# Bias rows, modulation rows and their spreading: from GpSimd's instruction stream to the queue of the weights

## The chip, the cores and the metric

The kernel runs on one core of one Trainium2 chip. The metric is the device time of one execution in microseconds (us); lower is better. Three runs of the kernel before took 854.05, 855.12 and 859.59 us; their median is 855.12 us. The profile shows one more execution of the same program, with a span of 851.9 us from its first instruction to its last.

The engines are named as the profile names them: PE is TensorE's matrix multiplies (PEld its weight loads), DVE is VectorE, ACT is ScalarE, POOL is GpSimd, SP is SyncE. SP computes nothing: it issues the transfers (DMAs) of the weights, in one hand-written order, on one DMA queue (q1 in the profile). POOL's transfers go by another queue (q0), ACT's by a third (q10).

## The reference, cut to what matters

Two groups of 128 tokens with 1024 channels (a prompt and a sample) go through one layer: modulated layer norm, a wide input projection, three token mixers, gates, an output projection, then a mixture of 64 experts of which each token takes 8, with one shared expert.

```python
mod = jax.nn.silu(cond) @ w_ada + b_ada
sh1, sc1, g1, sh2, sc2, g2 = [m[:, None, :] for m in jnp.split(mod, 6, axis=-1)]
h = _layer_norm(x) * (1.0 + sc1) + sh1
u = h @ w_in
...
a, s_final = _hgrn2_branch(uq, ui, uff, ufb, ug, lb, hgrn_norm, s0)
...
gates = jax.nn.sigmoid(ugate + b_gate).reshape(bsz, T, N_BRANCHES, D_MODEL)
merged = (gates[:, :, 0] * (a @ w_proj_hgrn) + gates[:, :, 1] * (f @ w_proj_fourier)
          + gates[:, :, 2] * (cv @ w_proj_conv))
x = _layer_norm(ALPHA * x + g1 * (merged @ w_out), ln1_g, ln1_b)
h = _layer_norm(x) * (1.0 + sc2) + sh2
ffn = _moe(h, w_router, b_router, w_exp_gate, w_exp_up, w_exp_down, w_sh_gate, w_sh_up, w_sh_down)
x = _layer_norm(ALPHA * x + g2 * ffn, ln2_g, ln2_b)
```

Three things of it meet in the change: `b_ada`, added to the modulation; `b_gate`, added to the gates' products; and the gated scan inside `_hgrn2_branch`, whose scores the kernel makes from keys and queries scaled by decays.

## The kernel before, in words

**Weights.** The dense weights come in chunks of 2 MB into a ring of three slots (`CHUNKS`, `ring_slot`). SP's program walks `CHUNKS` in order: for chunk n it waits until chunk n-3 has been used up (`chunk_used`, counted by PE), and issues the chunk's transfer (`weights`). In the middle of the list the chunks alternate: ("in", 6), ("ada", 4), ("in", 7), ("ada", 5) and so on up to ("in", 12), where ("in", c) is a block of 512 columns of `w_in` and ("ada", c) one of `w_ada`. An "in" chunk gives two products, (c, 0) and (c, 1); an "ada" chunk gives one short product, one row of modulation per token group.

**Scan steps.** Fourteen scan steps (7 levels for each token group) and two closing ones are woven between the products by `schedule`: two steps after (c, 0), one after (c, 1), from ("in", 5, 0) on. A step goes through four engines: DVE makes two differences, ACT exponentiates them, DVE scales the queries (`lev_q`), POOL multiplies the keys (`lev_k`, two multiplies a step), and PE multiplies both (L1662) into scores. PE's stream is fixed: product, then the steps due, then the next product.

**The rows of bias and modulation.** The modulation's columns 4 to 11 (eight rows) are used along the free axis of all 128 partitions, so each row takes a way round: DVE adds the bias row `b_ada_sb` to PE's product (`modulation_row`, L1139 and L1141) into `mod_row`; the row is stored to DRAM (`store_row`, L750) into `mod_dram`; when two rows of 512 are there they are read back to all partitions (`spread`, L761). The gates' bias rows `b_gate_sb` (256 KB each, the same row for all partitions, L790) have one home, so the next is loaded when DVE has added the last one (L1296). All of that, and the loads of `b_ada_sb` (L754), is issued by POOL. POOL's program follows the same `schedule`, steps first, so that the transfers and their waits stand between the multiplies of the keys, in the order in which the schedule names them.

**The experts.** After router and sorting, PE goes through sets of experts: gather tokens, up product (L1908), hidden values, down product (L1939), scatter back. Each expert's up weights (2 MB) and down weights (1 MB) come by SP's queue into six homes each; a home is loaded again when the set that used it is done (`up_done`, `y_done`). Before the second turn of this loop PE waits for `mod_stored`, that is for all eight stored rows, since the experts' buffers lie where `mod_row` lay:

```python
for m in mod_stored:
    pe.wait_ge(m, 16 * len(ADA_ROWS) // 2)
for j in range(1, TURNS):
```

The functions that the diff touches follow.

## Time and profile before

| what | value |
|---|---|
| three runs | 854.05, 855.12, 859.59 us |
| span of the profiled execution | 851.9 us |
| PE busy | 769.6 us (90%) |
| DVE busy | 280.2 us (33%) |
| ACT busy | 148.3 us (17%) |
| POOL busy | 39.3 us (5%), 60 instructions |
| DMA q1 (SP) | 272.20 MB, 80.2% of 16 engines' span |
| DMA q0 (POOL) | 4.79 MB, 1.7% |

The 3.2 us between the span and the median of the runs lie before the first and after the last instruction, or in the difference between executions. An engine's busy share is an average over stages: what limits the mixer (up to about 300 us) need not be what limits the experts (from about 357 us). POOL's busy time holds no waits, and no transfer that it issues counts as busy.

### The profile page before, as it was taken

What the parts mean: (1) busy time and instruction counts of PE and PEld (TensorE: products, weight loads), DVE (VectorE), ACT (ScalarE), POOL (GpSimd) and SP (SyncE); (2) the same over time, 40 slices, a digit from 0 to 9 for tenths busy, and PEclk for the clock granted to TensorE, in tenths of its full rate; (3) what the DMA queues carried; (4) which work ended last, traced back from release to release, by engine and by line L of the source; (5) the groups of instructions that cost most, each with busy time, mean ns of one, the idle gap of its engine ahead of it and who ended that gap; (6) DMA issues with size and microseconds to landing.
All of it is one profiled execution on the core that took longest, in us unless ns stands there. A gap on an engine that the chain in (4) does not pass through costs nothing.

```text
span 851.9 us, 11091 instructions
## 1 busy us (share of the span) xinstructions
PE 769.6 (90%) x4311; PEld 411.3 (48%) x4311; DVE 280.2 (33%) x614; ACT 148.3 (17%) x262; POOL 39.3 (5%) x60
## 2 busy tenths in 40 slices
PE   3899999988999998999999886989999998989874
PEld 2587486443554444955534342554555352533432
DVE  3121656853621539532222121222221221212016
ACT  1133232110312012301111010111121110111103
POOL 0000032323010000000000000000000000000000
PEclk9999999999999999999999998999999999989998
DMA  9975244656675288989899999999999999999981
GB/s 333 389 244 192 104 147 168 230 199 227 231 272 208 102 307 334 385 336 422 337 422 419 422 421 420 422 420 420 421 421 420 421 421 420 422 420 420 421 338 50
DMA packets 66132, 279.56 MB, mean 328 GB/s; under 512 B 6896, under 2 KB 8960, under 8 KB 41248
## 3 DMA queue, kind: packets, MB, share of 16 engines
q1 hardware_dynamic: 62592, 272.20, 80.2%
q0 software_dynamic: 1856, 4.79, 1.7%
q10 hardware_dynamic: 1632, 1.87, 0.7%
q8 instruction: 35, 0.57, 0.3%
q14 instruction: 17, 0.14, 0.0%
HBM read 277.23 MB, written 1.61 MB: 327 GB/s over the span
## 4 chain that ended last, share of the span: by engine, by line
PE 57%; DMA 25%; issue 7%; DVE 3%; SPq 2%; POOL 2%; ACT 2%; PEld 1%; PEldq 1%; DVEq 0%; ACTq 0%; POOLq 0%
PE bank L1908 18%; DMA up_homes<-in_w_exp_up 12%; DMA up_extra<-in_w_exp_up 9%; PE bank L1646 9%; PE bank L1939 5%; PE bank L1639 5%; PE bank L1891 3%; PE bank L1785 3%; PE bank L1959 3%; POOL lev_k L776 2%; PE bank L1607 2%; PE bank L1812 2%; DMA up_homes<-in_w_ada 1%; DMA up_homes<-in_w_sh_up 1%; PE bank L1591 1%
## 5 line engine op out<-in xcount | busy, mean ns | idle before, releaser
L1908 PE MATMUL bank<-up_homes,x_g 128*32 128x512 f32 (+2 forms) x1072 | 201.7, 620 | 24.8 <-DMA up_extra<-in_w_exp_up 13.8
L1908 PEld LDWEIGHTS bank<-up_homes,x_g 128*32 128x32 f32 (+2 forms) x1072 | 61.5, 122 | 123.4 <-issue 122.2
L1646 PE MATMUL bank<-up_homes,down_homes 128*128 128x512 f32 x256 | 112.5, 594 | 1.7 <-issue 1.7
L1939 PE MATMUL bank<-down_homes,hid_t 128*32 128x512 f32 (+2 forms) x584 | 91.0, 595 | 1.4 <-DMA down_homes<-in_w_exp_down 0.7
L1908 PE MATMUL bank<-up_extra,x_g 128*32 128x512 f32 (+1 forms) x288 | 85.2, 636 | 4.2 <-DMA up_homes<-in_w_exp_up 4.2
L1646 PEld LDWEIGHTS bank<-up_homes,down_homes 128*128 128x128 f32 x256 | 47.6, 190 | 61.5 <-issue 61.5
L1466 DVE TENSOR_TENSOR y_lo<-bank,y_hi 128x512 fp32r<-128x512 f32 x52 | 33.8, 686 | 104.0 <-ACT y_hi L989 104.0
L1456 DVE SCALAR_TENSOR_TENSOR hid<-silu_g,slot_gate,bank 128x256 f32<-128x256 f32 x26 | 12.5, 480 | 164.9 <-ACT silu_g L994 164.9
L1639 PE MATMUL bank<-down_homes,up_homes 128*128 128x256 f32 x224 | 49.3, 380 | 0.6 <-issue 0.6
L1959 PE MATMUL bank<-y_hi,put_back 128*128 128x512 f32 x108 | 44.6, 413 | 5.2 <-DVE y_lo L1466 3.4
L1939 PEld LDWEIGHTS bank<-down_homes,hid_t 128*32 128x32 f32 (+2 forms) x584 | 25.2, 115 | 47.6 <-issue 47.6
L1639 PEld LDWEIGHTS bank<-down_homes,up_homes 128*128 128x128 f32 x224 | 42.2, 190 | 6.9 <-issue 1.4
L1891 PE MATMUL bank<-pick,h_hi 128*128 128x256 f32 x208 | 44.1, 293 | 0.2 <-DVE sel L1424 0.2
L994 ACT ACTIVATE silu_g<-bank 128x256 f32<-128x256 f32 x26 | 10.0, 385 | 187.8 <-PE bank L1908 187.8
L1959 PE MATMUL bank<-y_lo,put_back 128*128 128x512 f32 x108 | 42.4, 393 | 0.0
L1891 PE MATMUL bank<-pick,h_lo 128*128 128x256 f32 x208 | 41.7, 282 | 0.0
L1939 PE MATMUL bank<-down_extra,hid_t 128*32 128x512 f32 (+2 forms) x96 | 39.9, 595 | 0.0
L1439 DVE COPY x_g<-bank 128x512 f32<-128x512 f32 x26 | 18.0, 692 | 49.5 <-PE bank L1891 49.5
L1004 ACT ACTIVATE hid_t<-bank 128x256 f32<-128x256 f32 x26 | 10.0, 384 | 135.7 <-PE bank L1931 135.6
L1908 PEld LDWEIGHTS bank<-up_extra,x_g 128*32 128x32 f32 (+1 forms) x288 | 21.9, 119 | 22.4 <-issue 22.0
L1891 PEld LDWEIGHTS bank<-pick,h_hi 128*128 128x128 f32 x208 | 31.9, 190 | 0.9 <-issue 0.4
L1891 PEld LDWEIGHTS bank<-pick,h_lo 128*128 128x128 f32 x208 | 32.1, 189 | 0.0
(278 smaller groups left out, 821.0 us busy)
## 6 DMA issues: line engine op xcount, KB each, us to landing
up_homes<-in_w_exp_gate SPq DMA_DIRECT2D x53, 1024.0 KB, 21.4
up_homes<-in_w_exp_up SPq DMA_DIRECT2D x53, 1024.0 KB, 23.8
down_homes<-in_w_exp_down SPq DMA_DIRECT2D x53, 1024.0 KB, 24.2
up_homes<-in_w_ada SPq DMA_DIRECT2D x12, 2048.0 KB, 9.4
up_homes<-in_w_in SPq DMA_DIRECT2D x12, 2048.0 KB, 9.3
up_extra<-in_w_exp_gate SPq DMA_DIRECT2D x11, 1024.0 KB, 22.0
up_extra<-in_w_exp_up SPq DMA_DIRECT2D x11, 1024.0 KB, 25.8
down_extra<-in_w_exp_down SPq DMA_DIRECT2D x11, 1024.0 KB, 24.2
```

The source lines that it names most:

```text
L776: nc.gpsimd.tensor_tensor(own(lev_k[:, at % 2]), own(kgate[:, d, :, tok(g)]), own(lev_e[:, at % 2]), ALU.mult).then_inc(k_ready, 1)
L1439: nc.vector.tensor_copy(x_g[:, 2 * p:2 * p + 2, :], y_bank[1][:, :].rearrange("p (k s) -> p k s", k=2)).then_inc(x_dve_ready, 1)
L1466: nc.vector.tensor_tensor(y_lo[:, h, :], y_bank[h][:, :], y_hi[:, h, :].bitcast(F32), ALU.subtract).then_inc(y_lo_ready, 1)
L1607: ins = mm(out[:, a * TOK:(a + 1) * TOK], w[:, k, ct * P:(ct + 1) * P], h_t[:, k, :], start=k == 0 and a == 0, stop=k == KD - 1 and a == 1)
L1639: ins = mm(halves[:, a], w[:, k, ct * P:(ct + 1) * P], h_t[:, k, :], start=k == 0, stop=k == KD - 1)
L1646: ins = mm(out[:, :], h_t[:, k, tok(h)], w[:, k, :], start=k == 0, stop=k == KD - 1)
L1785: ins = mm(out[:, :], left[:, k, tok(g)], right[:, k, cols], start=k == 0, stop=k == n_k - 1)
L1812: ins = mm(rotating(("shared", f))[:, b * TOK + g * P:b * TOK + (g + 1) * P], w_up[0][:, b, k, f * P:(f + 1) * P], h_t[:, k, tok(g)], star ...
L1891: ins = mm(y_bank[p % 2][:, u * SETS * QUAD:(u + 1) * SETS * QUAD], part[:, g, 2 * p + u, :], pick[:, g].rearrange("p i s -> p (i s)"), st ...
L1908: yield mm(gu_bank[slots, :].rearrange("p (b n) -> p b n", b=2), x_g[:, k, st * QUAD + slots.start:st * QUAD + slots.stop], w[i][:, k], st ...
L1939: yield mm(y_bank[h][slots, :], hid_t[:, f, slots], w[i][:, f * D + h * BANK:f * D + (h + 1) * BANK], start=f == 0, stop=f == 1, **where)
L1959: yield mm(acc_bank[2 * g + h][:, :], put_back[:, st, g, :], y[:, h, :], start=False, stop=True, skip_group_check=True)
```

## The change: what it does

POOL keeps the key multiplies alone. The loads of `b_ada_sb` and `b_gate_sb`, the stores of `mod_row` and the three spreads are issued by SP, on the queue of the weights. `b_gate_sb` gets three homes instead of one, each with a semaphore of its own. Where they stand in SP's order: a bias row goes right behind the weights of its own chunk; row i is stored four chunks behind its own "ada" chunk (`STORE_LAG`); a spread is issued five chunks behind the chunk of its second row (`SPREAD_LAG`); the spread of `scale2` stands ahead of ("ada", 10), behind a wait for `merged_ready`; rows 6 and 7 are stored behind the first expert loads. POOL's drain, one of four that make up `mixer_done`, comes right behind the last keys.

```diff
+BIAS_HOMES = 3
+STORE_LAG, SPREAD_LAG = 4, 5
...
-        b_gate_sb = mix("b_gate_sb", [P, BANK])
+        b_gate_sb = mix("b_gate_sb", [P, BIAS_HOMES, BANK])
...
+            def load_bias(n):
+
+                if n >= 2:
+                    sp.wait_ge(*evacuated(("ada", ADA_ROWS[n - 2])))
+                c = ADA_ROWS[n]
+                sp.dma_start(b_ada_sb[:, n % 2, :], b_ada[:, c * BANK:(c + 1) * BANK].rearrange("a n -> (a n)").partition_broadcast(G)).then_inc(b_ada_in[n % 2], 16)
+
+            def load_gate_bias(c):
+
+                i = c - 7
+                if i >= BIAS_HOMES:
+                    sp.wait_ge(*evacuated(("in", c - BIAS_HOMES, 1)))
+                sp.dma_start(b_gate_sb[:, i % BIAS_HOMES, :], row(b_gate[0, i * BANK:(i + 1) * BANK])).then_inc(b_gate_in[i % BIAS_HOMES], 16)
+
+            def store_row(n):
+
+                sp.wait_ge(*evacuated(("ada", ADA_ROWS[n])))
+                sp.dma_start(mod_dram[:, n * BANK:(n + 1) * BANK], mod_row[:, n % 2, :]).then_inc(mod_stored[n % 2], 16)
+
+            def spread(v, dst):
+
+                for s in mod_stored:
+                    sp.wait_ge(s, 16 * (v + 1))
+                for g in range(G):
+                    sp.dma_start(dst[:, g, :], row(mod_dram[g, v * D:(v + 1) * D])).then_inc(mod_in[v], 16)
+
+            row_chunks = [CHUNK_NO[("ada", c)] for c in ADA_LATE]
+            row_at = {n + STORE_LAG: i for i, n in enumerate(row_chunks)}
+            spread_at = {row_chunks[2 * v + 1] + SPREAD_LAG: (v, dst) for v, dst in ((0, mod_a), (1, mod_b))}
...
+                if chunk == ("ada", ADA_LAST[0]):
+                    sp.wait_ge(merged_ready, 2 * G)
+                    spread(2, scale2)
                 weights(n, chunk)
+                if chunk[0] == "in" and chunk[1] >= 7:
+                    load_gate_bias(chunk[1])
+                if chunk[0] == "ada" and chunk[1] in ADA_ROWS:
+                    load_bias(ADA_ROWS.index(chunk[1]))
+                if n in row_at:
+                    store_row(row_at[n])
+                if n in spread_at:
+                    spread(*spread_at[n])
...
             downs([1, 2, 3])
+            store_row(len(ADA_LATE))
             sp.wait_ge(table_ready, 1)
...
             downs([first])
+            store_row(len(ADA_LATE) + 1)
...
-                elif at[0] == "ada":
-                    next_bias(late)
-                    store_row(late)
-                    if late == 2:
-                        spread(0, mod_a)
-                    if late == 4:
-                        spread(1, mod_b)
-                    late += 1
-                elif at[1] >= 7 and at[2] == 0:
-                    if at[1] > 7:
-                        pool.wait_ge(*evacuated(("in", at[1] - 1, 1)))
-                    c = at[1] - 7
-                    nc.gpsimd.dma_start(b_gate_sb[:, :], row(b_gate[0, c * BANK:(c + 1) * BANK])).then_inc(b_gate_in, 16)
-            pool.wait_ge(merged_ready, 2 * G)
-            spread(2, scale2)
             nc.gpsimd.drain().then_inc(mixer_done, 1)
-            next_bias(late)
-            for n in range(late, len(ADA_ROWS)):
-                store_row(n)
...
-                    dve.wait_ge(b_gate_in, 16 * (c - 6))
-                    nc.vector.tensor_tensor(gates[:, g, b, h * BANK:(h + 1) * BANK], rotating(at)[:, :], b_gate_sb[:, :],
+                    home = (c - 7) % BIAS_HOMES
+                    dve.wait_ge(b_gate_in[home], 16 * ((c - 7) // BIAS_HOMES + 1))
+                    nc.vector.tensor_tensor(gates[:, g, b, h * BANK:(h + 1) * BANK], rotating(at)[:, :], b_gate_sb[:, home, :],
```

The first place is POOL's stream at the scan steps 6 and 7, the first two behind the product ("ada", 4). Before, with the wait for DVE's evacuation of that product (`bank_free0`) in the stream:

```order
L776 TENSOR_TENSOR lev_k<-up_homes,lev_e 128x128x2
L754 DMA b_ada_sb<-in_b_ada 2x512
L750 DMA mod_dram<-mod_row 2x512 [waits bank_free0]
L776 TENSOR_TENSOR lev_k<-up_homes,lev_e 128x256 [waits scratch_ready,exp_ready]
L776 TENSOR_TENSOR lev_k<-up_homes,lev_e 128x256
L776 TENSOR_TENSOR lev_k<-up_homes,lev_e 128x4x64 [waits scratch_ready,exp_ready]
L776 TENSOR_TENSOR lev_k<-up_homes,lev_e 128x4x64
L790 DMA b_gate_sb<-in_b_gate 128x512
```

The same place of POOL's stream in the changed kernel:

```order
L794 TENSOR_TENSOR lev_k<-up_homes,lev_e 128x128x2
L794 TENSOR_TENSOR lev_k<-up_homes,lev_e 128x256 [waits scratch_ready,exp_ready]
L794 TENSOR_TENSOR lev_k<-up_homes,lev_e 128x256
L794 TENSOR_TENSOR lev_k<-up_homes,lev_e 128x4x64 [waits scratch_ready,exp_ready]
L794 TENSOR_TENSOR lev_k<-up_homes,lev_e 128x4x64
L794 TENSOR_TENSOR lev_k<-up_homes,lev_e 128x8x32 [waits scratch_ready,exp_ready]
```

The multiplies now wait only for the exponentials (`exp_ready`) and for PE's release of their buffer (`scratch_ready`); the three transfers and one wait have left the stream.

The second place is SP's stream in the expert stage, at the down load of the first set whose experts the router picks. Before:

```order
L619 DMA up_homes<-in_w_exp_up 128x2048
L624 TENSOR_LOAD load_expert [waits split_free]
L624 ISA x2
L667 ISA
L667 DMA down_homes<-in_w_exp_down 128x2048
L624 TENSOR_LOAD load_expert [waits up_done]
```

The same place of SP's stream in the changed kernel:

```order
L621 DMA up_homes<-in_w_exp_up 128x2048
L626 TENSOR_LOAD load_expert [waits split_free]
L626 ISA x2
L710 ISA
L710 DMA down_homes<-in_w_exp_down 128x2048
L645 DMA mod_dram<-mod_row 2x512 [waits bank_free2]
L626 TENSOR_LOAD load_expert [waits up_done]
```

The store of the last modulation row (`mod_dram<-mod_row`, row 7) stands behind that down load, on the same queue; before, POOL issued it on its own.

## Rows read from the trace of the kernel before

**Rows 1.** Windows, expert stage: busy us of each engine, granted clock, DMA share, GB/s.
```profile
405.00:410.00 5.00, 5.00 (x34) 2.30 (x28) 0.83 (x2) 0.39 (x1) 0.00 (x0) 1.00 0.23 66
410.00:430.00 20.00, 20.00 (x158) 9.99 (x154) 5.05 (x14) 2.94 (x6) 0.00 (x0) 1.00 1.01 425
```

**Rows 2.** Waits of the whole span: us in total, times, longest us.
```profile
POOL mod_dram L750 <- DVE mod_row L1141: 135.9, 8, 26.7
DVE down_homes L1296 <- DMA b_gate_sb<-in_b_gate: 39.7, 6, 9.0
...
PE bank L1662 <- POOL lev_k L776: 6.9, 9, 2.6
```

**Rows 3.** Timeline of PE, scan steps: start us, us, instruction, idle before and releaser.
```profile
124.64 7.07 PE L1639 MATMUL bank<-down_homes,up_homes 128*128 128x256 f32 x32
...
133.33 7.07 PE L1639 MATMUL bank<-down_homes,up_homes 128*128 128x256 f32 x32
...
141.72 1.90 PE L1619 MATMUL bank<-up_homes,cond_s 128*2 128x512 f32 x16
143.91 7.10 PE L1646 MATMUL bank<-up_homes,down_homes 128*128 128x512 f32 x16 [0.29 <-issue]
...
196.16 1.13 PE L1662 MATMUL bank<-lev_q,lev_k 128*128 128x128 f32 x8 [2.59 <-POOL lev_k L776]
...
207.06 1.90 PE L1619 MATMUL bank<-up_homes,cond_s 128*2 128x512 f32 x16
```

**Rows 4.** Timeline of POOL, the same stretch, same columns.
```profile
149.10 0.52 POOL L750 DMA_DIRECT2D mod_dram<-mod_row  x1 [13.54 <-DVE mod_row L1141]
149.63 3.00 POOL L776 TENSOR_TENSOR lev_k<-up_homes,lev_e 128x256 f32<-128x256 f32 x4
...
192.76 0.52 POOL L750 DMA_DIRECT2D mod_dram<-mod_row  x1 [9.20 <-DVE mod_row L1141]
...
194.38 3.22 POOL L776 TENSOR_TENSOR lev_k<-up_homes,lev_e 128x256 f32<-128x256 f32 x4
```

**Rows 5.** Timeline of ACT: the exponentials of step 13.
```profile
187.84 0.63 ACT L921 ACTIVATE lev_e<-lev_e 128x512 f32<-128x512 f32 x1 [2.10 <-DVE tmp L1199]
```

**Rows 6.** Timeline of SP's queue: start and us of each issue.
```profile
143.73 0.37 SPq L601 DMA_DIRECT2D up_homes<-in_w_in  x1
160.85 0.55 SPq L599 DMA_DIRECT2D up_homes<-in_w_ada  x1
...
296.33 0.55 SPq L599 DMA_DIRECT2D up_homes<-in_w_ada  x1
...
320.95 0.55 SPq L599 DMA_DIRECT2D up_homes<-in_w_ada  x1
...
376.05 0.33 SPq L667 DMA_DIRECT2D down_homes<-in_w_exp_down  x1
...
407.69 0.33 SPq L619 DMA_DIRECT2D up_homes<-in_w_exp_gate  x1
```

**Rows 7.** DMA issues of the whole span: count, KB each, median us to landing.
```profile
down_homes<-in_w_exp_down SPq DMA_DIRECT2D x53, 1024.0 KB, 24.2
up_homes<-in_w_ada SPq DMA_DIRECT2D x12, 2048.0 KB, 9.4
...
mod_dram<-mod_row POOLq DMA_DIRECT2D x8, 4.0 KB, 4.7
```

**Rows 8.** DMA issues between 4 and 5 us: each landing of its own.
```profile
up_homes<-in_w_ada SPq DMA_DIRECT2D x1, 2048.0 KB, 11.6
b_ada_rows<-in_b_ada SPq DMA_DIRECT2D x1, 8.0 KB, 11.1
```

**Rows 9.** DMA issue at 376.05 us: its own landing.
```profile
down_homes<-in_w_exp_down SPq DMA_DIRECT2D x1, 1024.0 KB, 14.7
```

**Rows 10.** Timeline of PE, before the second turn of the experts.
```profile
383.35 7.13 PE L2060 MATMUL bank<-down_homes,hid_sh 128*128 128x512 f32 x16
390.85 1.03 PE L1874 MATMUL bank<-sel,pick 128*128 128x5 f32 x8 [0.37 <-issue]
```

More of the change, by code:

```diff
@@ L480, in hybrid_layer @@
         mod_in = [sem(f"mod_in{n}") for n in range(4)]
-        b_gate_in = sem("b_gate_in")
+        b_gate_in = [sem(f"b_gate_in{n}") for n in range(BIAS_HOMES)]
         b_ada_rows_in, b_ada_turned, b_ada_t_ready = sem("b_ada_rows_in"), sem("b_ada_turned"), sem("b_ada_t_ready")
@@ L739, in _ @@
         def _(pool):
-            def next_bias(n):
-                if n + 1 < len(ADA_ROWS):
-                    if n >= 1:
-                        pool.wait_ge(*evacuated(("ada", ADA_ROWS[n - 1])))
-                    load_bias(n + 1)
-            def store_row(n):
-                pool.wait_ge(*evacuated(("ada", ADA_ROWS[n])))
-                nc.gpsimd.dma_start(mod_dram[:, n * BANK:(n + 1) * BANK], mod_row[:, n % 2, :]).then_inc(mod_stored[n % 2], 16)
-            def load_bias(n):
-                c = ADA_ROWS[n]
-                nc.gpsimd.dma_start(b_ada_sb[:, n % 2, :], b_ada[:, c * BANK:(c + 1) * BANK].rearrange("a n -> (a n)").partition_broadcast(G)).then_inc(b_ada_in[n % 2], 16)
-            def spread(v, dst):
-                for s in mod_stored:
-                    pool.wait_ge(s, 16 * (v + 1))
-                for g in range(G):
-                    nc.gpsimd.dma_start(dst[:, g, :], row(mod_dram[g, v * D:(v + 1) * D])).then_inc(mod_in[v], 16)
-            load_bias(0)
-            late = 0
             for what, at in schedule(True):
-                if what == "stage":
-                    continue
                 if what == "step":
```

## Prediction

> **What bounds the kernel now.** I read the windows of the expert stage first, because a change in the mixer is worth only what the later stages pass on. From 410 us on the DMA engines are busy without a gap (share 1.01, 425 GB/s), just before that they are nearly idle (share 0.23 from 405 to 410 us) [rows 1]. So the expert stage streams weights at full rate, and its end lies a fixed amount of bytes behind the moment at which the last gap closes. What closes it is an issue of SP at 407.69 us [rows 6], for a home that PE has just used up; up to there PE's own instructions follow one another. Whatever PE gains or loses before 407.69 us should therefore come out at the end, one for one.
>
> Second, the list of waits. PE waits for the keys of POOL nine times, 6.9 us in total; POOL waits for DVE's modulation rows 135.9 us, eight times; DVE waits for the gates' bias rows 39.7 us, six times [rows 2]. The three are one story, which the timelines tell: POOL sits at a store for 13.5 and 9.2 us until DVE has made the row, and its key multiplies come right behind [rows 4]. The exponentials that the second of those multiplies need were made at 187.84 us, the multiplies begin at 194.38 us [rows 4, 5], and PE, which reached the scores earlier, stood idle 2.59 us for them at 196.16 us [rows 3]. The keys were late because of what stood ahead of them in POOL's stream, not because of their operands.
>
> **The change part by part.** *Keys without transfers ahead of them.* What a woven group takes when nothing is late can be read at the first steps, where POOL has no store to wait for: a (c, 0) product with two steps 133.33 - 124.64 = 8.69 us, a (c, 1) product with one step 141.72 - 133.33 = 8.39 us, an "ada" product 143.91 - 141.72 = 2.19 us [rows 3]. From 143.91 to 207.06 us [rows 3] there are three of the first, three of the second and two of the third: 26.07 + 25.17 + 4.38 = 55.62 us without waits, and 63.15 us measured. The gain is 7.5 us. The other end of this term is the listed waits, 6.9 us [rows 2], which leave out the overlap that a late start breaks; I take 7.5, which is read from products that ran beside on-time keys. This asks that the operands of the keys stay early. Without the store ahead of it the last pair of keys could start at about 188.5 us, when its exponential ends [rows 5], and takes half of the 3.22 us of four multiplies [rows 4], 1.6 us, so it would be ready at about 190.1 us; PE asked for it 2.59 us before 196.16 us, at 193.6 us. The cover there is 3.5 us.
>
> *Gate bias rows on SP.* They now follow the weights of their own chunk and land before that chunk's product begins. DVE's 39.7 us of waits [rows 2] should go. I cost this at nothing for the end: PE waited for POOL's keys, and no wait of PE for a bank that DVE had not emptied is in the list. It makes DVE's differences for the next step earlier, which adds to the cover above.
>
> *Waits on SP.* SP stands still at every wait of a store or a spread, with the next weights queued behind it. Between two issues of weights SP has long pauses: 143.73 to 160.85 us [rows 6], 17 us, of which the transfer just issued takes about 9.4 us [rows 7]. A store finds its row made long before, since it stands four chunks behind. A spread waits for a store that was issued behind 2 MB of weights, so about 9.4 us and a few more, still less than 17 us. I cost it at nothing; if that cover is gone, the next weights come late by the excess. The spread of `scale2` makes ("ada", 10) wait for the last merged values and pushes it from 296.33 us by some 2.5 us; SP's next duty is at 320.95 us [rows 6], so nothing stands behind it. The 28 more issues (8 bias rows, 6 gate rows, 8 stores, 6 spreads) at 0.33 to 0.55 us each [rows 6] fall into the same pauses.
>
> *Earlier `mixer_done`.* POOL's drain no longer stands behind a spread. SP's next issue after that wait is held by PE's use of the ring (320.95 us), so this gives nothing.
>
> *The last store.* This is where the change can lose. SP issues row 7 right behind the down load of 376.05 us [rows 6], and PE waits for it after the product block that ends at 383.35 + 7.13 = 390.48 us, before the instruction at 390.85 us [rows 10]. That down load landed 14.7 us after its issue [rows 9], at 390.75 us, behind the loads queued before it. How a small transfer fares behind a large one on this queue the trace shows at the start: 8 KB issued 0.7 us after 2 MB took 11.1 us where the 2 MB took 11.6 us [rows 8], so both landed within about 0.2 us. By that row the store lands at about 391 us and PE loses about 0.4 us. The ends: nothing, if it lands with its predecessor, and 390.75 + 4.7 - 390.85 = 4.6 us, if a whole store of POOL's kind (4.7 us from issue to landing [rows 7]) comes on top. I take 0.4 us, from the nearest row, and keep 4.6 for the range. PE's arrival and the loads of 371 to 376 us both hang on PE, so a faster mixer moves them together and doesn't change this sum.
>
> The Trainium skill ("DMA: Bandwidth & Descriptors", section on queues, rings and completion order) speaks against this move: each DMA engine takes the descriptors of one queue row in ring order and goes round between rows, so a store on POOL's row overtakes queued weights and one on SP's row does not; the 11.1 us of the 8 KB load agree [rows 8], and no run here shows a store on SP's row. The same page (section on the anatomy of a DMA) puts most of a fixed cost of about 2 us down to the receipt of the write, longest towards HBM; by that the sum would be up to 1.6 us longer (an estimate from that page).
>
> *Sum.* -7.5 + 0.4 = -7.1 us. The profiled execution goes from a span of 851.9 to 844.8 us; it stands 3.2 us below the median of the runs, which I keep: 855.1 - 7.1 = 848.0 us.
>
> **The rivals.** *The store lands late (slower).* If the store takes not the 14.7 us of its predecessor but the 24.2 us that a down load takes in the median of the whole span [rows 7], it lands near 400.7 us, PE stands 9.8 us at the second turn, and the time is 855.1 - 7.5 + 9.8 = 857.4 us. It decides from a landing at about 398.4 us on: there the 7.5 us are used up. For it: the loads of the stage are queued deep. Against it: the landing of the predecessor itself, 14.7 us [rows 9], shows a queue shorter at that moment than the median.
>
> *Another wait takes POOL's place.* With keys early, DVE's differences and ACT's exponentials decide. If the longest of the waits (2.59 us) stays, since DVE and POOL now work at the same time and slow each other, the gain is 4.9 us less 0.4: 850.6 us. For it: four keys took 3.00 to 3.22 us in some places [rows 4]. Against it: a cover of 3.5 us at the worst place.
>
> *The mixer's gain doesn't reach the end.* If the stream of experts is held by its own bytes from earlier than I think, or SP gets stuck in the mixer, the time stays at 855 us. Against it: the gap in the DMA share at 405 to 410 us [rows 1].
>
> *More than the keys.* If also DVE's 39.7 us [rows 2] held something that PE needed, say 3 us of its evacuations beyond the keys' waits, the time is 845 us. Against it: PE shows no such wait.
>
> **How the numbers follow.** Forecast 848.0 us, chance 0.62, of itself 846.5 to 849.5 us, the bounds of the first term and of a store between 0 and 2 us. Late store 0.10, another wait 0.13, no gain 0.06, more 0.09. The range goes from 845.0 us, where the last rival stands, to 853.0 us, just over the upper bound of the store's cost (855.1 - 7.5 + 4.6 = 852.2 us); outside are the late store, the lost gain and a little of the rest. About 1% is what a measurement of this kernel can tell from no change, 8.6 us: 846.6 us and below counts as faster. Only the upper part of the gain reaches that: 0.22. Slower by over 1% would need a loss of 16 us at the store or SP stuck in the mixer: 0.05. The rest, 0.73, lies within 1%.
>
> **What would show it.** In the profile after: PE's waits for `lev_k` shrink from 6.9 us to under 1 us; the stretch that now goes from 143.91 to 207.06 us takes about 55.6 us; POOL has no transfers and DVE no waits for `b_gate_sb`; SP issues each chunk of weights as soon as PE has used the third last; the wait of PE before the second turn of the experts stays under 1 us; the DMA gap before the expert stream closes about 7 us earlier than 407.69 us. I am wrong if PE waits there for `mod_dram` by several us, if a product waits for its weights in the mixer, or if the gap closes earlier and the end does not.

## The result, and the profile after

Four runs of the changed kernel took 841.74 to 843.95 us, median 843.11 us; the kernel before, four runs, 854.59 us. The ratio is 0.9874, 95% interval 0.9849 to 0.9899. The forecast was 848.0 us with a range from 845.0 us, so the gain came out larger than the range allowed: 11.5 us between these medians, 8.7 and 11.4 us between the medians of two later comparisons (below), where 7.1 us were forecast. The profiled execution took 843.95 us for a span of 842.1 us: 1.85 us lie around the span, and 1.8 to 2.0 us in every other run here.

The waits of the kernel after, whole span (us in total, times, longest), beside [rows 2]:

```profile
POOL lev_k L794 <- ACT lev_e L921: 160.1, 14, 108.7
...
PE bank L1813 <- DMA up_homes<-in_w_sh_up: 1.6, 1, 1.6
PE bank L1663 <- POOL lev_k L794: 0.2, 1, 0.2
```

POOL's multiplies wait for nothing but ACT's exponentials any more, and PE's 6.9 us for `lev_k` are 0.2 us; DVE's waits for `b_gate_sb` are gone from the list. `mod_dram` doesn't appear among PE's waits. The timeline of POOL, to be laid beside [rows 4]:

```profile
145.41 1.85 POOL L794 TENSOR_TENSOR lev_k<-up_homes,lev_e 128x256 f32<-128x256 f32 x2 [2.03 <-ACT lev_e L921]
...
185.51 2.09 POOL L794 TENSOR_TENSOR lev_k<-up_homes,lev_e 128x256 f32<-128x256 f32 x2 [2.03 <-ACT lev_e L921]
```

Each pair of keys begins when its exponentials are there; the last one is done at 187.60 us. The timeline of PE, beside [rows 3] and [rows 10], and at its end two products of the expert stage:

```profile
143.55 7.10 PE L1647 MATMUL bank<-up_homes,down_homes 128*128 128x512 f32 x16 [0.29 <-issue]
...
189.03 1.95 PE L1663 MATMUL bank<-lev_q,lev_k 128*128 128x128 f32 x16
...
199.17 1.90 PE L1620 MATMUL bank<-up_homes,cond_s 128*2 128x512 f32 x16
...
375.02 7.13 PE L2061 MATMUL bank<-down_homes,hid_sh 128*128 128x512 f32 x16
...
382.49 1.03 PE L1875 MATMUL bank<-sel,pick 128*128 128x5 f32 x8 [0.34 <-issue]
...
811.34 7.09 PE L1909 MATMUL bank<-up_homes,x_g 128*64 128x512 f32 x32 [0.54 <-DMA up_homes<-in_w_exp_up]
```

The stretch from 143.55 to 199.17 us takes 55.62 us, to the hundredth what the prediction worked out, 7.53 us less than in the profile of before that it read. Before the second turn of the experts (382.49 us) PE waits 0.34 us, for its own issue and not for the store. The issues of SP, beside [rows 6]:

```profile
143.37 0.38 SPq L603 DMA_DIRECT2D up_homes<-in_w_in  x1
...
159.39 0.56 SPq L601 DMA_DIRECT2D up_homes<-in_w_ada  x1
...
186.86 0.82 SPq L652 DMA_DIRECT2D up_homes<-mod_dram  x2
...
367.73 0.34 SPq L710 DMA_DIRECT2D down_homes<-in_w_exp_down  x1
368.11 0.34 SPq L645 DMA_DIRECT2D mod_dram<-mod_row  x1
...
399.33 0.34 SPq L621 DMA_DIRECT2D up_homes<-in_w_exp_gate  x1
```

The added issues stand in SP's pauses. The issue that closes the last gap of the stream comes at 399.33 us instead of 407.69, 8.36 us earlier. The landing of the down load ahead of the last store (issued at 367.73 us; [rows 9] before):

```profile
down_homes<-in_w_exp_down SPq DMA_DIRECT2D x1, 1024.0 KB, 14.2
```

It landed at 381.93 us, and PE went on at 382.49 us. The windows of the expert stage, beside [rows 1]:

```profile
397.00:402.00 5.00, 5.00 (x32) 2.31 (x26) 0.83 (x2) 0.39 (x1) 0.00 (x0) 1.00 0.30 90
402.00:422.00 20.00, 20.00 (x159) 9.91 (x155) 5.04 (x14) 2.94 (x6) 0.00 (x0) 1.00 1.01 423
```

The picture is that of before, 8 us earlier. By stage the 9.8 us of the two spans are: 0.36 us at the start (the product of 124.64 us [rows 3] stands at 124.28 us), 7.53 us in the stretch of the keys, 0.47 us at the shared expert's up product (a wait for `w_sh_up` of 2.05 us before, 1.58 us after), 8.36 us in all up to the gap. From there to the start of PE's last product both take nearly the same, 411.8 us before (819.52 - 407.69) and 412.0 us after (811.34 - 399.33). And then that product took 8.78 us before, in the timeline of PE:

```profile
819.52 8.78 PE L1908 MATMUL bank<-up_homes,x_g 128*64 128x512 f32 x32 [2.27 <-DMA up_homes<-in_w_exp_up]
```

After it took 7.09 us, so the end gained another 1.7 us. This last piece is in no step of the prediction, and it is what the later experiments are about. It is the up product of the pass that follows the sets (`late_pass`, for tokens that the sets had no place for); its weights are the last to come.

### The profile page after: what moved, and what is told of

It reads as the page before. It is cut to its first block, busy times and chain, and to the rows that moved or that the text cites. A ratio compares the mean times of both kernels' runs of the same rounds, so it can differ in the third digit from the quotient of the medians.

```text
span 842.1 us, 11092 instructions
## 1 busy us (share of the span) xinstructions
PE 768.7 (91%) x4311; PEld 410.5 (49%) x4311; DVE 280.2 (33%) x614; ACT 148.2 (18%) x262; POOL 27.3 (3%) x32
## 4 chain that ended last, share of the span: by engine, by line
PE 67%; DMA 21%; issue 3%; SPq 3%; DVE 2%; ACT 1%; PEld 1%; PEldq 1%; POOL 0%; DVEq 0%; ACTq 0%
PE bank L1909 18%; PE bank L1647 13%; DMA up_homes<-in_w_exp_up 12%; PE bank L1940 6%; DMA up_extra<-in_w_exp_up 6%; PE bank L1640 6%; PE bank L1892 4%; PE bank L1786 3%; PE bank L1960 3%; PE bank L1608 2%; PE bank L1663 2%; PE bank L1813 2%; SPq L621 1%; DMA up_homes<-in_w_ada 1%; PE bank L1620 1%
## 5 line engine op out<-in xcount | busy, mean ns | idle before, releaser
L794 POOL TENSOR_TENSOR lev_k<-up_homes,lev_e 128x256 f32<-128x256 f32 x28 | 27.1, 989 | 160.1 <-ACT lev_e L921 160.1
```

What stands on the lines that cost most here:

```text
L794: nc.gpsimd.tensor_tensor(own(lev_k[:, at % 2]), own(kgate[:, d, :, tok(g)]), own(lev_e[:, at % 2]), ALU.mult).then_inc(k_ready, 1)
```

## The experiments

In all of them the ratio is to runs of the kernel before on the same chip.

**What made the keys late: row_waits, keys_first, first_bias, after_again.** The first puts POOL's waits for DVE's rows back into the changed kernel, without the transfers:

```diff
+                elif what == "product" and at[0] == "ada":
+                    pool.wait_ge(*evacuated(at))
```

> The changed kernel, with POOL's waits for DVE's modulation rows put back between the keys; all transfers stay with SP. Theory K (what the change gained in the mixer is the waits ahead of the keys): the stretch of three woven groups grows from 55.6 us to 59 to 63 us, PE waits 3 to 7 us for the keys again, and the time is 846.5 to 850.5 us. Theory Q (what gained is that the transfers left POOL's own queue): it stays within 1.5 us of the changed kernel, 842 to 844.5 us.

The second is the kernel before, where POOL issues a row's transfers two steps later, behind the keys of the next (c, 0) product:

```diff
-                elif at[0] == "ada":
+                elif at[0] == "in" and at[1] >= 7 and at[2] == 0:
...
-                elif at[1] >= 7 and at[2] == 0:
```

> The kernel before, with POOL's transfers of a modulation row moved in its stream behind the keys of the next two steps; all transfers stay with POOL, and the gates' bias keeps one home. Theory K: the stretch of three woven groups falls from 63.2 us to 56 to 57 us and the time is 6 to 7.5 us under the kernel before, about 847 to 848.5 us; what is left to the changed kernel, 4 to 5 us, then belongs to the queue or to differences between executions. Theory Q: within 1.5 us of the kernel before.

The third is the kernel after with one transfer back on POOL, the first row of `b_ada`, at the program's start (SP leaves it out, and DVE waits for its own semaphore); the fourth is the kernel after unchanged.

```diff
+            c = ADA_ROWS[0]
+            nc.gpsimd.dma_start(b_ada_sb[:, 0, :], b_ada[:, c * BANK:(c + 1) * BANK].rearrange("a n -> (a n)").partition_broadcast(G)).then_inc(first_bias_in, 16)
```

> The changed kernel, with the first bias row alone loaded by POOL at the start of the program, as before. If that 4 KB transfer slows the first transfers of SP, the first wait of PE ends 0.3 to 0.5 us later than in the changed kernel (the chunk at 106.7 us begins at 107.1 us) and the time is 843.5 us; if not, no difference, and the 0.36 us at the start are a difference between executions.

> The changed kernel unchanged, to see how far two executions of one program differ stage by stage: the time again 842 to 844 us; the stretch of three groups 55.6 us to within 0.1 us if it belongs to the kernel; the last up product of the experts 7.1 us (full clock) or 8.8 us (lower clock) if that differs by execution.

Measured: row_waits 849.19 us (ratio 0.9947, 0.9929 to 0.9966), keys_first 846.64 us (0.9915, 0.9896 to 0.9934), first_bias 843.38 us (0.9888, 0.9868 to 0.9909), after_again 844.37 us (0.9889, 0.9870 to 0.9907). The stretch of the keys took 60.8, 57.4, 55.6 and 55.6 us. The timeline of POOL in row_waits shows the old picture with no transfer in it:

```profile
175.29 1.88 POOL L794 TENSOR_TENSOR lev_k<-up_homes,lev_e 128x256 f32<-128x256 f32 x2 [1.69 <-ACT lev_e L923]
191.80 3.23 POOL L794 TENSOR_TENSOR lev_k<-up_homes,lev_e 128x256 f32<-128x256 f32 x4 [14.63 <-DVE mod_row L1143]
```

POOL stands 14.6 us for a row, then multiplies two steps at once. In keys_first the transfers and their waits are all still there, on POOL's queue, but behind the keys:

```profile
145.69 1.86 POOL L776 TENSOR_TENSOR lev_k<-up_homes,lev_e 128x256 f32<-128x256 f32 x2 [2.03 <-ACT lev_e L920]
147.50 0.57 POOL L754 DMA_DIRECT2D b_ada_sb<-in_b_ada  x1
150.02 0.52 POOL L750 DMA_DIRECT2D mod_dram<-mod_row  x1 [1.95 <-DVE mod_row L1140]
```

So the order in POOL's stream holds most of the gain, not the queue: the waits alone give back 60.8 - 55.6 = 5.2 of the 7.5 us, and moving them without leaving POOL wins 63.15 - 57.4 = 5.7 of the 7.5 us.

**The rest of the stretch: gate_waits.** The kernel after with POOL's waits for the gates' evacuations back:

```diff
+                elif what == "product" and at[0] == "in" and at[1] > 7 and at[2] == 0:
+                    pool.wait_ge(*evacuated(("in", at[1] - 1, 1)))
```

> The kernel after, with the waits of POOL for the evacuation of the gates' products back between its keys, and still no transfers on POOL. row_waits, which put the waits for the modulation's rows back, made the stretch 60.8 us where the kernel after has 55.6 and the kernel before 63.15, so 2.4 us were not explained by it. If the waits for the gates' evacuation are the rest, the stretch takes about 58 us here and the time is 846 to 847 us. If they cost nothing (the evacuation that POOL waits for is three products old), the stretch stays at 55.6 us and the time at 844 us, and the rest belongs to what the transfers themselves take in POOL's stream.

844.98 us (0.9900, 0.9881 to 0.9919), stretch 55.64 us: nothing. The 2.4 us between row_waits and the kernel before are not these waits; what is left to explain them is the transfers between the keys (0.5 to 1.1 us each in POOL's timeline) and DVE's waits for the gates' bias rows (39.7 us before, 36.5 us in keys_first, none in row_waits), which I didn't take apart. In keys_first, where both are still there, the stretch is 57.4 us.

**The last store: store_late.** The kernel after with the store of the last row two up loads later:

```diff
             downs([first])
-            store_row(len(ADA_LATE) + 1)
             for s in range(FIXED_SETS + 1, N_SETS):
                 ups(loads_of(s)[s == FIXED_SETS + 1:])
+                if s == FIXED_SETS + 1:
+                    store_row(len(ADA_LATE) + 1)
```

> The kernel after, with the store of the last row moved behind the two up loads that SP issues next (374.6 to 376.6 us in the trace of after). A theory that the store lands with its predecessor in the queue, and that everything up to the gap passes to the end one for one: the predecessor lands about 11.8 us behind 376.6 us, at 388 to 389 us, PE stands 5 to 7 us ahead of the second turn (0.34 us in the kernel after), and the time rises by as much, to 849 to 851 us. A theory that the second turn has slack in front of the gap (the gap closes by something other than PE's stream): PE stands as long, and the time rises by less than 2 us, to 844 to 846 us.

856.73 us (1.0044, 1.0030 to 1.0058), slower than the kernel before. Its timeline of SP:

```profile
377.23 0.38 SPq L621 DMA_DIRECT2D up_homes<-in_w_exp_up  x1
377.66 0.32 SPq L645 DMA_DIRECT2D mod_dram<-mod_row  x1
...
412.40 0.34 SPq L621 DMA_DIRECT2D up_homes<-in_w_exp_gate  x1
```

its issue at 377.23 us with its own landing:

```profile
up_homes<-in_w_exp_up SPq DMA_DIRECT2D x1, 1024.0 KB, 15.6
```

and its timeline of PE:

```profile
392.64 1.84 PE L1876 MATMUL bank<-sel,pick 128*128 128x5 f32 x8 [9.67 <-DMA mod_dram<-mod_row]
```

The load lands at 377.23 + 15.6 = 392.83 us (to the tenth that the view gives) and PE goes on at 392.64 us: the store lands with its predecessor, to within 0.2 us, as the first theory had it. The Trainium skill ("DMA: Bandwidth & Descriptors", section on queues, rings and completion order) has each DMA engine take the descriptors of one queue row in ring order; the two times agree. The Trainium skill ("DMA: Bandwidth & Descriptors", section on the anatomy of a DMA, which follows a transfer issued by GpSimd) puts most of a fixed cost of about 2 us down to the receipt of a write; nothing of that size came on top of the predecessor's landing here. In a later profile of the kernel after (after_third, below) PE's short wait at this place is one for the store:

```profile
381.61 1.03 PE L1875 MATMUL bank<-sel,pick 128*128 128x5 f32 x8 [0.37 <-DMA mod_dram<-mod_row]
```

What was expected of store_late was mis-sized, though: the wait was 9.7 us and not 5 to 7, since the load took 15.6 us and I had taken 11.8. The gap closed 412.40 - 399.33 = 13.1 us later than in the kernel after: 0.8 us were lost ahead of the wait, 9.3 us in it (9.67 for 0.34), and 2.9 us behind it (from 392.64 to 412.40 us are 19.76 us, from 382.49 to 399.33 us 16.84 us). The windows of store_late show where these come from (the third number from the end is the granted clock):

```profile
380.00:390.00 10.00, 2.97 (x7) 0.95 (x5) 0.00 (x0) 0.00 (x0) 0.00 (x0) 0.78 1.02 424
390.00:400.00 10.00, 7.36 (x37) 7.39 (x38) 0.69 (x1) 0.92 (x2) 0.00 (x0) 0.53 0.44 184
```

After the idle time the granted clock from 390 to 400 us was 0.53 of full speed: PE ran at the lower of its two levels, 1.2 instead of 2.4 GHz (1.84 us for eight instructions that take 1.03). So the prediction's rival of the late store was sound in kind and too cheap: had the store landed late, the loss would have been the wait and the clock behind it.

**The mixer's end: drain_late.** The kernel after with POOL's drain held until about 313 us:

```diff
+            pool.wait_ge(product_ready, PRODUCT_NO[("out", 1, 0)] + 1)
             nc.gpsimd.drain().then_inc(mixer_done, 1)
```

> The kernel after, with POOL's drain (one of the four that make up the mixer's end) held until PE has done the third block of the output projection, about 313 us, where the kernel before reached it at 314.4 us. The prediction costed the earlier drain at nothing, since SP's next issue behind that wait is held by the ring until then anyway. By that the time stays at 843 to 845 us and the shared expert's up product waits as in the kernel after (1.3 to 2.0 us). If the earlier drain did give something, that wait grows by 0.5 to 1.5 us and the time goes to 844.5 to 846 us.

844.03 us (0.9892, 0.9874 to 0.9910), wait for `w_sh_up` 1.4 us. The earlier drain gives nothing, as costed.

**A better order of two loads: load_early, load_early_again.** In the kernel after SP issues one half of the second expert's up weights ahead of the shared expert's and the other half later. Here both go out right behind the first expert's:

```diff
-                if chunk == ("shared_up", 0):
-                    sp.wait_ge(mixer_done, 4)
-                    load_up(1, expert_of(1), parts=[0])
...
                     load_up(0, expert_of(0))
+                    sp.wait_ge(mixer_done, 4)
+                    load_up(1, expert_of(1))
...
-            load_up(1, expert_of(1), parts=[1])
```

> A candidate that may beat both: the kernel after, with the whole load of the second expert's up weights issued right behind the first expert's, behind the same wait for the mixer's end, instead of one half ahead of the shared expert's up weights and one half later. In the kernel after PE waits 1.3 to 1.7 us for the shared expert's up weights. If they come earlier by the half megabyte that no longer stands ahead of them, that wait shrinks towards nothing and the time falls by up to 1.6 us, to about 842.5 us. If the queue is short of bytes there in any case, or the wait for the mixer's end now holds up the dense weights behind it, the time stays at 844 us or rises by a few us.

> load_early once more, beside drain_late. In its first profile the wait of the shared expert's up product (1.3 to 2.2 us in the kernel after and its variants) was gone and the product behind it took 3.79 us instead of 5.44 us; the time was 841.53 us. If both belong to the order of the loads, they are seen again here, the stretch from that product to the pick of the rows takes 17.7 us instead of 19.4 us, and the time is 841 to 842.5 us, about 3 us under drain_late. If the first was chance, the product takes 5.4 us again and the time is 843 to 845 us.

841.53 us (0.9860, 0.9838 to 0.9882) and 841.56 us (0.9859, 0.9842 to 0.9876), the fastest two kernels, 2.5 to 3.5 us under two neutral variants of the kernel after on the same chips (gate_waits 844.98, drain_late 844.03 us). The product behind that wait, first in load_early:

```profile
329.16 3.79 PE L1811 MATMUL bank<-down_homes,up_homes 128*128 128x128 f32 x32
```

and in load_early_again:

```profile
331.43 3.81 PE L1811 MATMUL bank<-down_homes,up_homes 128*128 128x128 f32 x32 [1.38 <-DMA up_homes<-in_w_sh_up]
```

The first has no wait, the second has 1.38 us again, so the order alone doesn't remove it in every execution (that profile is also the slowest of its four runs, 843.61 us against 841.22 to 841.77 us). In a third profile of this order (load_warm, below) there was none. Why it comes and goes I can't say. And the wait is the smaller part. The same product with the old order of the loads, in the kernel after and then in after_third:

```profile
330.02 5.44 PE L1813 MATMUL bank<-down_homes,up_homes 128*128 128x128 f32 x32 [1.58 <-DMA up_homes<-in_w_sh_up]
330.73 3.81 PE L1813 MATMUL bank<-down_homes,up_homes 128*128 128x128 f32 x32 [1.60 <-DMA up_homes<-in_w_sh_up]
```

Load_early closes the gap at 396.82 us, 2.51 us ahead of the kernel after. Of these, 0.86 us are the earlier start of this product and 1.65 us the product itself, which ran partly at the lower clock in the kernel after (granted clock 0.50 from 332 to 334 us). In after_third it ran at the full clock behind the same wait, without the new order. How much of the gain belongs to the order of the loads is therefore not shown.

**The last product: before_again, warm_last, warm_late, warm_two, load_warm, before_third, after_third.** First the kernel before again, for its profile:

> The kernel before, unchanged, once more, with a profile beside those of the other runs. In six profiles the last landing of expert weights comes 411.7 to 411.9 us after the issue that closes the last gap of the weights' queue, but the product behind that landing takes 8.80 us in the kernel before and in keys_first and 7.10 us in the kernel after and its variants. If that belongs to the program (the end of its stream meets the clock at another place), this profile shows 8.8 us again, and the kernel after really gains about 1.7 us there. If it belongs to the single execution, it shows either value. Also read here: the start of the product ('in', 5, 0), so far 106.9 us in the kernel before and 106.2 to 106.7 us in the kernel after, and the wait of the shared expert's up product, so far 0.9 to 2.1 us. Time: 853 to 855 us, ratio 1.000.

853.29 us (1.0007, 0.9993 to 1.0022), last product 8.78 us, start of ("in", 5, 0) at 107.6 us where the first profile had 107.1; in the kernel after and its variants it lies between 105.9 and 107.6 us (106.8 us in first_bias), so the 0.36 us at the start belong to no change. I then looked for what goes with the 8.78 us, and found the idle time of PE just ahead of them. Multiplies that do no work for the result were put there, to fill it. In warm_last they stood ahead of the wrong product (the last set's, not the one behind the sets):

```diff
+                if s == N_SETS - 1:
+                    seen = up_home_at[up_home(N_LOADS - 4)].rearrange("p (b k n) -> p k b n", b=2, k=KD)
+                    for _ in range(8):
+                        mm(gu_bank[0:2 * SLOTS, :].rearrange("p (b n) -> p b n", b=2), x_g[:, 0, st * QUAD:st * QUAD + 2 * SLOTS], seen[:, 0], start=True, stop=True)
```

> The kernel before, with eight matrix multiplies of 64x512 put ahead of PE's wait for the weights of the last set's up product, into the bank that this product then overwrites; they use weights that are long there. In three profiles of kernels whose rows go by POOL the engine stands 2.3 to 2.4 us there and the product behind takes 8.78 us; in seven of kernels whose rows go by SP it stands 0.4 to 1.9 us and the product takes 7.09 us. Theory: the longer idle time ahead of the product is what lets the granted clock fall in it, so the last 1.7 us of the result are a matter of how full PE is there. Then, with some 1.7 us of the 2.3 us filled, the product takes about 7.1 us, the end comes about 1.7 us earlier and the time is about 851.5 us, ratio 0.998. Rival: the idle time has nothing to do with it, and the clock falls by something that differs between the programs earlier on; then the product still takes 8.8 us and the time stays at 853.2 us.

856.79 us (1.0032, 1.0012 to 1.0052), slower: the eight calls gave sixteen instructions and 7.1 us of work, where PE had 1.3 to 2.2 us to wait, and pushed everything behind. It tells nothing of its theories, except that the last product, now without a wait, took 7.09 us. Then ahead of the right one:

```diff
+                for _ in range(4):
+                    mm(gu_bank[0:2 * SLOTS, :].rearrange("p (b n) -> p b n", b=2), x_g[:, 0, 0:2 * SLOTS], x_g[:, 2:4, :], start=True, stop=True)
                 for arrives in late_up_in:
                     pe.wait_ge(arrives, val(Count(t, 32, 32)))
```

> The kernel before, with four matrix multiplies of 64x512 (about 0.44 us each, as warm_last showed) between PE's scatter and its wait for the weights of the last product, the one of the pass behind the sets. In twelve profiles this product took 8.78 us where PE had stood 2.1 to 2.4 us ahead of it, and 7.09 us where it had stood 0 to 1.9 us. Theory: the idle time ahead of it decides over its clock. Then the wait shrinks from 2.3 to about 0.5 us, the product takes 7.1 us, and the time falls by 1.7 us, to about 851.5 us (ratio 0.998). Rival: what decides is something further back in the stage; the product takes 8.8 us and the time stays at 853.2 us.

> load_early with the same four multiplies: a candidate for the fastest. Where the last product runs at its full clock already, as in the two profiles of load_early (waits of 0.55 and 1.51 us), there is nothing to gain, and where the wait is 0.55 us the multiplies push the product back by about 1.2 us. By the theory of the idle time the product takes 7.1 us whatever the wait, and the time is 841 to 843 us, with no gain over load_early (841.5 us). If instead some executions of load_early do run the last product at the low clock, the median falls to about 840.5 us.

855.66 us (1.0011, 0.9992 to 1.0031) and 843.74 us (0.9885, 0.9853 to 0.9917): still too much, 3.5 us of multiplies for an idle time of at most 2.5 us, and load_warm stands 2.2 us above load_early. With two calls instead of four, and the unchanged kernels once more:

> The kernel before with half the multiplies of warm_late ahead of the last product: warm_late's took 8 x 0.44 = 3.5 us, more than the idle time of 2.3 us, and in its profile the product before the last ran at the low clock, so PE came there 2 us later than in the other profiles of this program. Here they take 4 x 0.44 = 1.8 us. Theory of the idle time: with a wait of under 1.9 us, whatever came before, the last product takes 7.1 us; where PE comes early (2.3 us of idle time without the multiplies) the end is 1.7 us earlier, where it comes late (0.5 us) 1.2 us later, so the median moves by -1.7 to +1.2 us from 853.5 us. Rival: the product takes 8.8 us although the wait is under 1.9 us.

> The kernel before once more, for its profile: how long PE stands ahead of the last product and how long this takes. If the long wait (over 2 us) and the 8.78 us belong to the program, they are here again. If they belong to the single execution, as the multiplies of warm_late (a late arrival) and drain_late (an early one) suggest, either is seen; with a product before the last at the low clock there is a short wait and 7.1 us, with one at the full clock a long wait and 8.8 us. Time 853 to 855 us.

> The kernel after once more, for the same reading. Two profiles of it showed a wait of 0.54 and 0.55 us and 7.09 us. If that belongs to the program, it is here again; if to the single execution, either is seen, with the same rule: a product before the last at the low clock goes with a short wait. Time 843 to 845 us, ratio 0.987 to 0.990.

852.90 us for warm_two (1.0004, 0.9980 to 1.0027, no difference in time), 853.87 us for before_third (0.9995, 0.9975 to 1.0014), 843.28 us for after_third (0.9881, 0.9844 to 0.9917). The product ahead (the last up product of the sets, in its first group of instructions) and the last product, in the timeline of PE of before_third:

```profile
794.46 0.63 PE L1908 MATMUL bank<-up_homes,x_g 128*32 128x512 f32 x3 [2.15 <-DMA up_extra<-in_w_exp_up]
...
819.55 8.78 PE L1908 MATMUL bank<-up_homes,x_g 128*64 128x512 f32 x32 [2.49 <-DMA up_homes<-in_w_exp_up]
```

of after_third (the group at 786.46 us is the third of the product ahead):

```profile
785.49 0.63 PE L1909 MATMUL bank<-up_homes,x_g 128*32 128x512 f32 x3 [2.24 <-DMA up_extra<-in_w_exp_up]
...
786.46 1.14 PE L1909 MATMUL bank<-up_homes,x_g 128*32 128x512 f32 x3
...
810.56 7.09 PE L1909 MATMUL bank<-up_homes,x_g 128*64 128x512 f32 x32 [1.73 <-DMA up_homes<-in_w_exp_up]
```

of warm_two:

```profile
815.77 1.93 PE L1990 MATMUL bank<-x_g 128*64 128x512 f32 x4
818.35 7.09 PE L1908 MATMUL bank<-up_homes,x_g 128*64 128x512 f32 x32 [0.65 <-DMA up_homes<-in_w_exp_up]
```

and the window of before_third in which the product begins, with the granted clock 0.57:

```profile
820.00:824.00 4.00, 4.00 (x14) 1.52 (x12) 0.00 (x0) 0.00 (x0) 0.00 (x0) 0.57 1.00 409
```

All profiles in which nothing was pushed behind the landing, by the wait of PE ahead of the last product; the last column is the time from the issue that closes the gap to the end of the span:

| profile | wait, us | last product, us | gap closed to end, us |
|---|---|---|---|
| before_third | 2.49 | 8.78 | 444.4 |
| before_again | 2.37 | 8.78 | 444.4 |
| before | 2.27 | 8.78 | 444.2 |
| keys_first | 2.26 | 8.78 | 444.2 |
| drain_late | 2.09 | 8.79 | 444.2 |
| store_late | 1.86 | 7.09 | 442.5 |
| after_third | 1.73 | 7.09 | 442.9 |
| row_waits | 1.56 | 7.09 | 442.8 |
| load_early_again | 1.51 | 7.09 | 442.7 |
| first_bias | 1.49 | 7.09 | 442.6 |
| warm_two | 0.65 | 7.09 | 442.7 |
| after_again, load_early, after | 0.54 to 0.55 | 7.09 | 442.7 to 442.9 |
| gate_waits | 0.42 | 7.09 | 442.7 |

The order is without exception, and warm_two, the program of before with the idle time filled, falls among the short ones: the idle time ahead of the last product goes with its clock, and with that some 1.6 us of the end. Load_warm and warm_last, whose multiplies pushed the product back, fit: PE doesn't wait ahead of it, and the granted clock is 1.00 all through it. In all three the product ahead took 7.1 us, as where the wait is long. In time warm_two shows no gain; its twelve runs spread from 850.6 to 859.3 us. The three profiles speak for the idle time as the cause, the median doesn't confirm that filling pays.

Whether the wait is long is a matter of the execution, with odds that differ by program: in the kernel before and keys_first it was long four times of four (where warm_late shows that it need not be: there the product ahead ran at the low clock, PE came 2 us later, and without the multiplies the wait would have been short). In the timeline of PE of warm_late:

```profile
795.37 1.07 PE L1908 MATMUL bank<-up_homes,x_g 128*32 128x512 f32 x3 [2.17 <-DMA up_extra<-in_w_exp_up]
```

In the kernel after and its variants it was long once in ten. In the nine others the product ahead ran partly at the low clock, hidden behind the stream of weights, and took up the idle time: from its start to its end it took 8.4 to 9.8 us there (8.8 us in after_third, where the clock fell after its first groups). In the five profiles with a long wait, and in warm_two, it took 7.1 us. What makes the odds differ stays open.

## Why the prediction was wrong

**Keys: the mechanism right, the size too small on average.** -7.5 us forecast, -7.53 us between the two profiles; row_waits and keys_first show that most of it, 5.2 to 5.7 us, was the waits ahead of the keys. That the size agrees to the hundredth is luck in part. In six profiles of programs that are the kernel before up to this place the stretch took 63.15 us (before), 63.17 (before_third), 63.84 (warm_last), 63.93 (before_again), 64.73 (warm_late) and 64.82 us (warm_two); in the ten of the kernel after and its variants that leave POOL's multiplies without a late row it took 55.60 to 55.64 us. In the four longest the granted clock fell behind PE's wait for the last pair of keys, as in the timeline and the window of before_again:

```profile
196.63 3.49 PE L1662 MATMUL bank<-lev_q,lev_k 128*128 128x128 f32 x16 [2.63 <-POOL lev_k L776]
...
196.00:198.00 2.00, 1.37 (x6) 1.40 (x7) 0.00 (x0) 0.00 (x0) 2.00 (x3) 0.57 1.02 382
```

In the profile that the prediction read, the clock stayed at 1.00 behind 2.59 us. The mean of the six is 63.94 us, so the keys on time give some 8.3 us (an estimate from these profiles), 0.8 us more than the forecast, which had the clock behind this wait at nothing. The cover of the last pair was tighter than I had it: the keys were ready at 187.60 us and used from 189.03 us, 1.4 us and not 3.5, since PE's products moved earlier too. It held.

**Waits on SP, mixer's end: right, at nothing.** drain_late leaves the time where it is, and SP's issues in the mixer stay in their pauses. **Gate rows: not shown apart.** gate_waits leaves the time where it is too, but no run puts DVE's waits for the bias rows back; what they cost lies in the part of the stretch that row_waits leaves unexplained.

**The last store: +0.4 us forecast, nothing measured** (PE's wait there is 0.34 and 0.37 us, and was 0.37 before). The mechanism was the one costed: it lands with its predecessor. Nothing like the upper end, 4.6 us, was seen.

**Pass-through: right.** "One for one" from PE's stream through the closing of the gap to the last landing held over shifts from +4.7 to -11 us: 411.8 to 412.2 us from the gap to the start of the last product in all fifteen profiles of the table, and the last column of the table differs by the last product alone. But the prediction took the landing for the end. **This is the step that failed:** "its end lies a fixed amount of bytes behind the moment at which the last gap closes". The bytes end there; behind them stand a last product of PE and its clock, and that was no constant. In the profile of before it took 8.78 us, partly at the lower clock, which I had not looked at; in the profile after, 7.09 us. It gave 1.7 us more. How many of the timed runs had it slow isn't on record; only the profiled executions show it.

**The base.** I kept 3.2 us between the span and the median of the runs. About 1.85 us of it lie around the span in every run; the other 1.35 us were a median of three runs that stood high. Later medians of the kernel before are 852.98 to 854.65 us.

Together: 848.0 - 1.35 (base) - 1.7 (last product) - 0.4 (store) = 844.55 us, and with the 0.8 us of the clock behind the keys 843.75 us; the three medians of the kernel after are 843.11, 843.28 and 844.37 us. No one of these terms alone takes the first result into the range: 843.11 + 1.7 = 844.8 us is still under 845.0 us. The 0.36 us at the start and the 0.47 us at the shared expert are within what unchanged kernels differ by from profile to profile (107.1 to 107.6 us before and 106.2 to 107.4 us after; 1.3 to 2.05 us). The inner range of the forecast, 846.5 to 849.5 us, doesn't follow from its terms at the lower end: 855.1 - 7.5 us and a store at nothing make 847.6 us. The lower end of the whole range stood at the rival "more than the keys"; no run shows its mechanism, more of DVE's evacuations, but something of its size did occur. The range left no room below the sum for a clock that the sum took for constant.

## What to carry to other kernels

Waits of a slow helper engine are charged to whatever stands next in its stream: look at what is queued ahead of the late operand before giving the work to another engine; here moving the waits behind the keys, on the same engine and queue, had most of the gain. Follow the chain to the last instruction and not to the last landing, and read the clock of what stands behind it: a product that ran partly at half the clock in the profile of before is a term of its own, for which the range needs room on the faster side. The reverse holds as well: behind a wait of some 2.6 us one profile of before showed the full clock and the next one didn't, so read such a place in more than one. And take the base from the profiled execution's own time around its span, not from a median of three.

## What the runs showed of the hardware

A wait of PE can cost more than its length. Behind 9.7 us of idle time in store_late PE ran at the lower clock and lost 2.9 us more. Behind the 2.6 to 2.7 us ahead of the last pair of keys it lost 0.7 to 1.7 us more in four profiles of six and nothing in two. Behind 2.1 to 2.5 us ahead of the last product it lost 1.7 us, and behind 0.4 to 1.9 us nothing.

Of these places, only at the last product does the length of the idle time sort the profiles. Ahead of the product before it, in programs that are the same up to there, 2.17 us were followed by the low clock in warm_late (1.07 us for the first group of matmuls) and 2.15 us by the full clock in before_third (0.63 us). At the shared expert's up product, 0.92 us in keys_first were followed by the low clock (5.44 us) and 1.60 us in after_third by the full one (3.81 us). The Trainium skill ("TensorE: Matmul & The Clock Gate", section on the HAM clock gate) says that the monitor behind it runs freely and doesn't start with the kernel, so that equal kernels differ in it. That equal instructions differ here fits this; no run here shows the reason.
